# Attention steps in which ScalarE copies transposed probabilities first and takes exponents second, with waits by head and negated scores

**Profile.** One profiled execution on the slowest core, in us unless ns is written; L12 is line 12 of the kernel. 1 busy time (PEld: TensorE's weight loads), 2 busy tenths in 40 slices (PEclk: granted clock), 3 DMA queues, 4 the chain that ended last, 5 costly groups with the idle time before them and its releaser, 6 DMA issues. The chain is left out here.

```text
span 3042.4 us, 24643 instructions
## 1 busy us (share of the span) xinstructions
PE 2820.1 (93%) x9741; PEld 1277.8 (42%) x9741; DVE 779.3 (26%) x1998; ACT 431.1 (14%) x950; POOL 56.6 (2%) x149
## 2 busy tenths in 40 slices
PE   8998898999999998999999899787999889889888
PEld 4545544444444444444544444444333323233232
DVE  2398623011001314340000244644111111111111
ACT  2124412000001002211000122231000000000000
POOL 0000000000000000110000010000000000000000
PEclk9999999999999999999999999898999999999999
DMA  7230012122212201682121111222999999999998
GB/s 279 69 111 14 1 42 83 61 77 83 83 62 80 83 28 56 210 287 83 56 83 56 55 57 56 76 84 103 427 428 428 428 428 429 428 428 428 428 428 374
DMA packets 107472, 570.71 MB, mean 188 GB/s; under 512 B 11578, under 2 KB 12364, under 8 KB 82940
## 3 DMA queue, kind: packets, MB, share of 16 engines
q1 hardware_dynamic: 99248, 538.64, 44.0%
q0 software_dynamic: 6768, 29.43, 2.8%
q10 hardware_dynamic: 1372, 1.51, 0.2%
HBM read 567.43 MB, written 6.32 MB: 189 GB/s over the span
## 5 line engine op out<-in xcount | busy, mean ns | idle before, releaser
L205 PE MATMUL banks<-hT,ring 128*128 128x512 f32 x1024 | 441.5, 594 | 5.1 <-PEq L298 5.1
L205 PEld LDWEIGHTS banks<-hT,ring 128*128 128x128 f32 x1024 | 195.0, 191 | 250.4 <-issue 250.4
L2902 PE MATMUL banks<-ring,second_arena 128*64 128x512 f32 x1024 | 232.0, 597 | 29.7 <-DMA ring<-in_w_up 16.0
L324 PE MATMUL banks<-ring,m_u 128*128 128x512 f32 x512 | 220.3, 592 | 1.6 <-PEq L178 1.6
L1984 PE MATMUL banks<-ring,second_arena 128*128 128x512 f32 x512 | 220.6, 593 | 0.0
L2902 PE MATMUL banks<-second_arena 128*64 128x512 f32 x768 | 174.5, 598 | 17.5 <-DMA second_arena<-in_w_gate 15.0
L324 PEld LDWEIGHTS banks<-ring,m_u 128*128 128x128 f32 x512 | 97.0, 190 | 123.4 <-issue 123.4
L1984 PEld LDWEIGHTS banks<-ring,second_arena 128*128 128x128 f32 x512 | 97.5, 191 | 121.7 <-issue 121.7
L2902 PEld LDWEIGHTS banks<-ring,second_arena 128*64 128x64 f32 x1024 | 70.0, 136 | 184.0 <-issue 133.6
L2902 PE MATMUL banks<-ring,mod 128*64 128x512 f32 x512 | 114.7, 596 | 12.7 <-DMA ring<-in_w_down 12.7
L3022 DVE TENSOR_TENSOR x_rows<-banks,x_rows 128x512 f32<-128x512 f32 x64 | 44.3, 692 | 282.4 <-PE banks L2938 282.4
(11 more groups left out here) (563 smaller groups left out, 2897.0 us busy)
## 6 DMA issues: line engine op xcount, KB each, us to landing
ring<-in_w_up SPq DMA_DIRECT2D x48, 2048.0 KB, 30.5
ring<-in_w_down SPq DMA_DIRECT2D x48, 2048.0 KB, 33.7
ring<-in_w_gate SPq DMA_DIRECT2D x32, 2048.0 KB, 34.0
second_arena<-in_w_gate SPq DMA_DIRECT2D x32, 2048.0 KB, 30.7
second_arena<-in_w_down SPq DMA_DIRECT2D x24, 2048.0 KB, 35.4
second_arena<-in_w_up SPq DMA_DIRECT2D x16, 2048.0 KB, 32.4
hT<-in_w_up SPq DMA_DIRECT2D x16, 2048.0 KB, 33.8
second_arena<-in_w_ada POOLq DMA_DIRECT2D x32, 768.0 KB, 4.7
```

The costliest lines, as they stand in the source:

```text
L205: mm = nc.tensor.matmul(o, w[:, k, a:z], src[:, ka, 0:ntok], start=(ka == 0), stop=(ka == kc * kgroups - 1))
L324: mm = nc.tensor.matmul(g.psum[:, b * NT + m, :], act[:, ka, m * P:m * P + P], w[:, k, :], start=(ka == 0), stop=(ka == kc * kgroups - 1))
L2902: mm = nc.tensor.matmul(g.psum[64 * e:64 * e + 64, bank, :], lhs(q * half + k)[:, 64 * e:64 * e + 64], w[:, e, k, :], start=first, stop=last)
```

**Timings so far.**

| what | before |
|---|---|
| median of 3 runs | 3049.75 us |
| profiled execution: its time, its span | 3044.21 us, 3042.4 us |
| TensorE busy | 2820.1 us (93%) |
| VectorE busy | 779.3 us (26%) |
| ScalarE busy | 431.1 us (14%) |
| attention of the first block, about | 265 to 366 us of the span |
| attention of the second block, about | 1957 to 2023 us of the span |
| DMA, from about 2130 us to the end | 428 GB/s |

**Task.**

```python
logits = einsum(q, k) * scale + bias_or_mask
p = softmax(logits)            # exp(logits - max), divided by the row's sum
out = einsum(p, v)
```

**Modification.** In `attend_steps` the maximum of the scores becomes a minimum of the negated scores, so that it is the exponent's bias as it stands, and the separate negation on VectorE is gone; the exponent negates its input with `scale=-1.0`. ScalarE's loop has the copies of step s - lag ahead of the exponents of step s. VectorE copies only for odd `apart` steps; ScalarE makes all the copies of the other steps. TensorE's transposes wait for the copy of the same head of the step before, and no longer for both. The parameter `warm` was 0 and is removed. In the expert layer the adding back of the first half of `y` is split: two token tiles after the first half of the last pair's last column block, the other two after its second half.

```diff
-    def copied_by_act(s):
-        return s + 1 + s // 2 + 1
-
-    def copied_by_dve(s):
-        return (s + 1) // 2
-
-    def wait_copied(eng, s):
-        eng.wait_ge(*s_copied_a.at(copied_by_act(s)))
-        if s:
-            eng.wait_ge(*s_copied_v.at(copied_by_dve(s)))
+    by_dve = [st["apart"] and s % 2 for s, st in enumerate(steps)]
+
+    def wait_copied(eng, s, e):
+        n = sum(by_dve[:s + 1])
+        if e and by_dve[s]:
+            eng.wait_ge(*s_copied_v.at(n))
+        else:
+            eng.wait_ge(*s_copied_a.at(2 * s + e + 1 - sum(by_dve[:s])))
...
-                    if s:
-                        wait_copied(pe, s - 1)
                     for e in range(2):
+                        if s:
+                            wait_copied(pe, s - 1, e)
                         for j in range(step["nk"] // P):
                             mm = nc.tensor.transpose(g.psum[:, 4 + e, j * P:j * P + P], probs[:, s % B, e, j * P:j * P + P],
                                                      g.ident[:])
...
-                    wait_copied(pe, ops[v][-1])
+                    for e in range(2):
+                        wait_copied(pe, ops[v][-1], e)
...
-                                                      g.psum[:, (s % 2) * 2 + e, 0:step["nk"]], step["bias"][e], scale,
-                                                      NEG * 10, ALU.add, ALU.max, st[:, s % 8, 0, e:e + 1])
-                    g.vlink(ins)
-                    v_.tensor_scalar(st[:, s % 8, 1, :], st[:, s % 8, 0, :], -1.0, None, ALU.mult).then_inc(s_peak.up(), 1)
+                                                      g.psum[:, (s % 2) * 2 + e, 0:step["nk"]], step["bias"][e], -scale,
+                                                      -NEG * 10, ALU.add, ALU.min, st[:, s % 8, 1, e:e + 1])
+                    ins.then_inc(s_peak.up(), 1)
...
-                    if 0 <= s - lag < S and (s - lag) % 2:
+                    if 0 <= s - lag < S and by_dve[s - lag]:
                         copy_turned(s - lag)
...
-                        ins = nc.scalar.activation(p, p, ACT.Exp, bias=st[:, s % 8, 1, e:e + 1],
+                        ins = nc.scalar.activation(p, p, ACT.Exp, bias=st[:, s % 8, 1, e:e + 1], scale=-1.0,
                                                    accum_out=st[:, s % 8, 2, e:e + 1])
...
                 for s in range(S + lag):
+                    if s >= lag:
+                        copy_turned(s - lag, 0)
+                        if not by_dve[s - lag]:
+                            copy_turned(s - lag, 1)
                     if s < S:
                         exponent(s)
-                    if s >= lag:
-                        copy_turned(s - lag, 0)
-                        if not (s - lag) % 2:
-                            copy_turned(s - lag, 1)
...
-            def scatter_half(c):
+            def scatter_half(c, tiles=range(NT)):
 
                 pe.wait_ge(s_y.sem, (pairs - 1) * 2 + (s_y.base + c + 1))
-                for tt in range(NT):
+                for tt in tiles:
...
-                        if last and b == 1 and kg == 0:
-                            scatter_half(0)
+                        if last and b == 1:
+                            scatter_half(0, (2 * kg, 2 * kg + 1))
```

More of the change, by code:

```diff
@@ L534, in _, with attend_steps @@
                     at += a
-def attend_steps(g, name, steps, probs, keyed, scale, lag, warm=0, rows=None):
+def attend_steps(g, name, steps, probs, keyed, scale, lag, rows=None):
     nc = g.nc
@@ L632, in _ @@
                         scores(s)
-                    if s == 0:
-                        for _ in range(warm):
-                            nc.tensor.matmul(g.psum[:, 7, :], g.ident[:], g.causal[:, 0:BANK], start=True, stop=True)
                     if 0 <= s - lag < S:
```

**After the run.** The kernel now needs 1.0% less time.

The kernel after takes 3019.24 us in the median of four runs (3017.66 to 3019.48), against 3050.03 us for the kernel before in the same set (3048.73 to 3051.51). The ratio is 0.9898, with a 95% interval of 0.9881 to 0.9915: 30.8 us faster. The forecast of 3036.3 us had the direction right and less than half of the size; the time lies under its range.

What follows compares the result with a forecast made beforehand. The prediction took the expert weight stream, at full DMA rate and starting only behind both attentions, to set the end. Its terms, -6.4 - 8 + 1 = -13.4 us, gave 3036.3 us, range 3027 to 3044 us.

Steps and rivals of the forecast that it cites:

- What the attentions save moves the end by as much: Both attentions: the expert weight stream starts only after them, so their savings move it earlier, microsecond for microsecond.
- 0.8 of the 1.37 us: Second attention: 0.8 us gained per pair of steps, 8 pairs, 6.4 us in all.
- In the first attention 8 us: First attention: copy waits of 5.6 us and negations of 5.4 us, together 11.0 us, taken as 8 us for overlap.
- The split of the adding back: Very end: VectorE's adds of the last two tiles delay the second half of y, a loss of 1 us.
- The way to a slower kernel: Exponents waiting behind copies: 0.53 us added to each of 48 steps, about 3075 us; slower by over 0.2%: chance 0.04.

**Why the prediction had the direction right and the size wrong.**

The kernel became 30.8 us faster (ratio 0.9898, 0.9881 to 0.9915), and 13.4 us had been forecast.

**The main cause** is that TensorE's transposes hardly wait any longer for the copies of the transposes before them. ScalarE's copies had stood behind two exponents in its program, and VectorE's odd copies behind its maximum and division; the change brings the first forward and, but for the odd steps of differential attention, gives the second to ScalarE. In the two attentions TensorE's idle time fell from 34.0 us (19.6 + 14.4) to 11.3 us (5.7 + 5.6) in the profiled executions. Of that idle time the transposes' waits that ended at a copy were 31.4 us before (18.8 + 12.6) and 3.5 us after, while waits for VectorE's division grew by 3.8 us. With ScalarE's old order put back, and everything else as changed, the kernel took 3039.87 us, 21 us more than with the new order. The kernel before with ScalarE's new order alone took 3036.60 us: the order needs the other parts, because the transposes then wait 1.21 us for VectorE's copy instead of 1.61 us for ScalarE's. With the order and with transposes that wait for the copy of their own head only, it took 3031.51 us; with the negation gone and the adding back split too, but the odd copies still on VectorE, 3024.56 us. The steady pace of two steps in the second attention follows the same stairs, all at a granted clock of 1.00: 7.69, 7.29, 6.80, 6.60 and, with the whole change, 6.44 us.

The Trainium skill says in "TensorE: Matmul & The Clock Gate", under "Architectural detail: the array is 16× 32×32, not 1× 128×128", that ScalarE and VectorE are strict FIFO. The trace agrees: in the kernel before, transposes ended at 1988.72 us and ScalarE stood idle until 1989.29 us, yet their copy began at 1990.72 us, after both exponents of a later step.

The steps of the prediction, one by one:

- **What the attentions save moves the end by as much, since the stream of expert weights starts only behind them.** Right. The first products of the expert stage began at 2121.0 us before and at 2094.9 us after, 26.1 us earlier, and the span ended 25.0 us earlier.
- **In the second attention 0.8 of the 1.37 us between the pace of two steps and TensorE's own 6.33 us would be gained, 6.4 us in all.** The mechanism was right and the size was not: 7.69 us became 6.44 us, 1.25 us gained, which makes 8 x 1.25 = 10.0 us. The forecast held back 0.57 us for the chain of scores, minimum, division and transposes, but only 0.11 us of it stayed, 6.44 - 6.33 us; the rest runs beside TensorE's other work. The stage as a whole gained 13.9 us: 8.8 us of idle time and 5.1 us of TensorE's busy time (see the clock below).
- **In the first attention 8 us, from 5.6 us of waits for ScalarE's copies and 5.4 us of negations.** This step failed most: 20.7 us were gained. It took the wait for ScalarE's copies to be the 5.6 us that the profile names so. In the timeline 18.1 of the transposes' 18.8 us of idle time end 0.09 to 0.15 us behind a copy by ScalarE, also the 9.6 us that the row has under "issue", which the forecast left out. The transposes' idle time fell to 3.7 us, TensorE's in the whole stage by 13.9 us, and its busy time by 6.8 us, from 82.4 to 75.6 us for the same 560 matmuls, neither of which the forecast had. The negations were nearer: with them put back alone the first attention took 85.2 instead of 81.2 us, 4.0 us more, some of it by a lower granted clock.
- **The split of the adding back costs about 1 us.** Right: from the last awaited weights to the second half's adding back it took 15.10 us before and 15.88 us after, 0.78 us more, because VectorE adds the last two tiles before it makes the second half.
- **The way to a slower kernel: exponents held up behind copies that wait for a transpose, 25 us.** It did not happen. In the second attention ScalarE had idled 31.3 us ahead of its exponents, for VectorE; after, it idled 9.0 us there, in one wait at the start, and 10.9 us ahead of its copies, for TensorE. In the steady steps each of these waits is 1.48 us and falls while TensorE works.
- **The granted clock was not in the forecast.** In the profiled executions TensorE's busy time fell by 11.9 us inside the attentions, where the clock rose, and grew by 9.2 us between them, so the clock is worth 2.7 us there. In the timed executions it may be worth more. An estimate from them: a mean clock of 0.979, which most of before's 22 executions beside the experiments had, is (1 - 0.979) x 3047 = 64 us lost, and 0.982, the mean of after's four (0.981 to 0.984), is 54 us, so some 10 of the 30.8 us at the most. It is not the main cause: the pace of two steps above was read at 1.00 throughout. That the shorter waits are what kept the clock up in the attentions is likely but not shown, since no run changed the one without the other.

The sum of the two traces closes: 22.7 us of idle time and 11.9 us of busy time in the attentions, less 9.2 us between them, and with 0.4 us gained in the expert stage and 0.8 us lost at the end, make 25.0 us. The 5.8 us to the timed 30.8 us are before's profiled execution against its median; in which stages its other executions lost them no trace shows.

**What to carry to other kernels.**

Where an engine runs one program in order, look at what stands in front of the instruction that another engine waits for: a short copy out of PSUM that frees a bank belongs ahead of long work that nobody needs as soon. Change the order and the next wait, here a copy on another engine, may take over most of the place at once (7.69 to 7.29 us of a possible 6.44), so ask of each part what waits next once it is done. For the size, begin with all the idle time of the engine that bounds the stage and the pace of its own work, and look in the timeline at what ended just before each wait did: here 9.6 us under "issue" were the same wait for a copy, without its name.

**What the runs showed of the hardware that was not expected.**

The lower of TensorE's two clock levels, 1.2 and 2.4 GHz, was not spread evenly over the kernel before but lay more densely in its attentions (a granted clock of 0.93 and 0.89 there, of 0.98 between them). Here are stretches of 5 us of the kernel before (the granted clock is the third column from the end, as a share of 2.4 GHz):

```profile
264.00:269.00 5.00, 4.20 (x16) 2.10 (x16) 3.52 (x18) 2.46 (x9) 0.00 (x0) 0.50 0.01 3
...
319.00:324.00 5.00, 3.71 (x30) 2.86 (x29) 4.75 (x21) 3.15 (x13) 0.00 (x0) 1.00 0.00 0
324.00:329.00 5.00, 4.59 (x24) 3.03 (x25) 3.17 (x16) 2.55 (x11) 0.00 (x0) 0.66 0.00 2
```

And of the kernel after:

```profile
264.00:269.00 5.00, 3.54 (x22) 1.66 (x22) 4.28 (x20) 2.98 (x12) 0.00 (x0) 1.00 0.00 0
...
319.00:324.00 5.00, 2.85 (x22) 1.88 (x24) 4.83 (x20) 3.10 (x12) 0.00 (x0) 1.00 0.02 3
324.00:329.00 5.00, 5.00 (x38) 2.77 (x36) 4.93 (x19) 3.98 (x14) 0.00 (x0) 1.00 0.00 0
...
344.00:349.00 5.00, 2.35 (x17) 1.70 (x18) 1.74 (x3) 1.62 (x3) 0.00 (x0) 0.95 0.00 0
349.00:354.00 5.00, 5.00 (x9) 1.96 (x8) 0.00 (x0) 0.00 (x0) 0.00 (x0) 0.71 0.00 0
```

At 264 us the work in front was the same in both, yet one execution stood at the lower level and the other at the upper. Before the fall at 324 us TensorE had been busy 3.71 of 5 us; after's fall came behind its attention, where TensorE had been busy 2.35 of 5 us, and into a stretch that is all matmuls. Not every idle stretch is followed by a fall: after's TensorE was busy 2.85 of 5 us from 319 us on, and the next stretch stayed at the upper level. Nor did the lower level simply move out behind the attentions: over the first 100 us behind the first attention both executions lost equally much, and the 9.2 us gathered over the 1590 us up to the second attention (an estimate from the granted clock of 10 us stretches: no difference after 100 us, 1.7 us after 200, 3.4 us after 1000, 8.0 us at the end). Whether the change caused these 9.2 us is not shown; they are no more than single executions of the kernel before differ by (3041.01 to 3051.13 us). The Trainium skill's "TensorE: Matmul & The Clock Gate", Part 1, under "What's actually happening", says that the throttled level is the default and that activity releases it. The falls here agree, as they stand behind stretches with 3.71 and 2.35 of 5 us busy.

The granted clock goes with the spread of the times. Among all the runs of the kernel before beside the six experiments, those with a mean granted clock of 0.981 took 3041.01 and 3042.22 us (and 3044.16 us), those at 0.979 took 3047.53 to 3051.13 us (those at 0.980 lie from 3044.78 to 3050.16 us). The difference of 0.002 over a span of 3047 us is 6 us of TensorE's work, an estimate of about the size of the spread. The profiled execution of before had 0.981 and lay 5.8 us under the median, so the clock is the likely reason; no second trace of that kernel shows it.
